# First two panels after a norm worked on chunk by chunk in four PSUM banks, the third panel in the other half of PSUM

## The chip, the cores and the metric

One core of a Trainium2 chip runs the whole program. The metric is the device time of one execution in microseconds (us); a run's time is slightly more than the span between the first and the last instruction that its profile shows. The median of three timed runs of the kernel before is 1440.91 us (1440.76 to 1440.97).

Names used: PE is TensorE's matrix multiplication, PEld its weight load, DVE is VectorE, ACT is ScalarE, POOL is GpSimd, SP is SyncE (here it only issues transfers). PSUM has eight banks per partition; the program calls four of them `PG` and the other four `PX`.

## The reference

Two transformer-like layers in a row on 512 tokens of width 1024, in float32, batch 1, with a norm at the end. Cut to what is computed around the change:

```
# first layer
x  = x + rms_norm(mix @ w_out, attn_post_g)          # x2
h2 = rms_norm(x, ffn_pre_g)
u  = h2 @ w_up                                       # 1024 -> 8192
c  = conv3(u) + conv_b;  g, val = split(c)
x  = x + rms_norm((gelu(g) * val) @ w_down, ffn_post_g)   # x3
# second layer
xn = rms_norm(x, norm_gain)
z  = xn @ w_in                                       # q, c_kv, q_idx, k_idx, w_idx, ...
c_kv  = rms_norm(c_kv);  k_idx = layer_norm(k_idx)
w_idx = w_idx * 8 ** -0.5
# then sparse attention with top-k over an index score, a gated linear recurrence, two projections, a final norm
```

Both attention parts, the recurrence and all other products are computed too; they are not touched by the change.

## The kernel before

Activations are kept transposed: features on the 128 partitions, 512 tokens along the free axis. A tensor of width 1024 is eight chunks of 128 x 512. Every large weight matrix is cut into *panels* of 1024 x 256, one panel giving two output tiles of 128 x 512. There are 100 panels, grouped into stages; `up0` (the first quarter of `w_up`, eight panels) and `in2a` (the first seven panels of the second layer's `w_in`) are the two stages that the change rewrites. `FIRST[name]` is the number of a stage's first panel.

**Three products per panel chunk.** To get float32 precision out of the float32r format, weight and activation are each split into a high part (rounded copy) and a low part (the rest): `WH`, `WL`, `XH`, `XL`. Each product is three matmuls: high x high, high x low, low x high. A panel is 2 tiles x 8 chunks x 3 = 48 matmuls.

**How a panel is fed.** SP loads raw panels into `RAW` (two slots). ACT makes `WH` of panel p+2 in slot p % 2 (`hi`, `hi_ahead`, L699) once `panel_done` says that panel p no longer needs the slot. Then DVE (`lo`, L1123, in `up0`) or POOL (L317, in `in2a`) makes `WL` and raises `w_lo`. So there are two slots of split weights, for two panels. PE (`one_panel`, L324 to L340) waits for `w_lo`, for `evac` (the tile's PSUM banks read out), does the 48 matmuls into two banks of `PG`, and raises `panel_done`. DVE reads the two banks out, multiplied by the norm's factor `R`, and raises `evac`.

**The stages behind a norm.** The norm's gain is put into the activation before the product and its factor `R` (one number per token) after it, when PSUM is read out, so a stage can start before its norm is known. Ahead of `up0` and `in2a` the function `post` (L1343 to L1359) makes the activation chunk by chunk: DVE scales (L1349) and adds the residual (L1353), ACT writes `XH` (L749), DVE writes `XL` (L1357) and raises `x2_split` (or `x3_split`). PE starts the first panel after the first chunk, taking the panel's chunks in the order in which they come (`ready` in `one_panel`). Meanwhile ACT squares the chunks and DVE adds the squares (`add_pairs`, L1100, raising `n3_acc` or `n5_acc`). After the first panel PE sums the squares over the partitions (`mean_square`, L371), ACT turns the sum into `R` by a logarithm and an exponential (`factor`, L732 and L734), and DVE reads the first panel out (L1391 in `up0`, L1444 in `in2a`). `gemm_norm` puts this together.

**What stands in a row on each engine** is the order in which the program writes it; every engine takes its own instructions strictly in that order. On ACT `factor` stands ahead of the first `hi` of the stage, that is, of the third panel's weights. On DVE the read-out of a panel stands ahead of `lo` of the panel two later. In `up0` ACT then does for each panel: `hi`, the first tap of the convolution, the high part of the panel before, and `tanh` of the panel (which waits for DVE's polynomial, `inner`); the next panel's `hi` stands behind that `tanh`.

**Small products in `in2a`.** Between its panels PE does `w_idx` (24 matmuls with 8 columns of weights, L540 to L542, into `PX` bank 0), `kv_sums` (two sums over partitions, L547 into `PX` bank 3 and L549 into bank 1), `ln_sums` (`PX` bank 2) and `turns` (bank 3). `w_idx` needs `WIH` (ACT, L924) and `WIL` (DVE, L1441). DVE scales the result of `w_idx` into `WXT` (L1448, raising `wxt`) after reading out the third panel.

Of the kernel before, what the change touches and what calls it, by code (L numbers as in the profile page):

```python
# [18 lines left out]
F32 = mybir.dt.float32  # L19
F32R = mybir.dt.float32r  # L20
I32 = mybir.dt.int32
ALU = mybir.AluOpType
# [3 lines left out]
P = 128  # L26
# [53 lines left out]
def build(nc, panels, xT, cols_in, lamv_in, wi_in, rgw_in, uk_in, uv_in, outT):  # L80
    spill = nc.dram_tensor("x2_spill", (P, DC, S), F32, kind="Internal").ap()
    with ExitStack() as ctx:
# [152 lines left out]
        def once(name):  # L235

            if name not in named:
                named[name] = sem(name)
            return named[name]
# [81 lines left out]

        @block.tensor
        def _(pe):
            def one_panel(p, s, xh=XH, xl=XL, ready=None):  # L324

                pe.wait_ge(w_lo, p + 1)
                if not (isinstance(p, int) and p < 2):
                    pe.wait_ge(evac, p - 1)
                order = [(m, c) for m in range(2) for c in range(DC)]
                if ready is not None:  # L330
                    order = [(m, c) for c in range(DC) for m in range(2)]
                for m, c in order:
                    if ready is not None and m == 0:
                        pe.wait_ge(ready[0], ready[1] + c + 1)
                    ms = slice(m * P, (m + 1) * P)
                    o = PG[:, 2 * s + m, :]
                    pe.matmul(o, WH[:, s, c, ms], xh[:, c, :], start=(c == 0), stop=False)  # L337
                    pe.matmul(o, WH[:, s, c, ms], xl[:, c, :], start=False, stop=False)  # L338
                    mm = pe.matmul(o, WL[:, s, c, ms], xh[:, c, :], start=False, stop=(c == DC - 1))  # L339
                mm.then_inc(panel_done, 1)  # L340
# [39 lines left out]
            def gemm_norm(name, norm, src, ready, more={}):  # L380


                acc = once(norm + "_acc")
                gemm(name, ready=(once(ready), 0),
                     after={0: lambda: mean_square(norm, [(acc, 1, src[:, 0, :]), (acc, 1, src[:, 1, :])]), **more})

            pe.wait_ge(consts, 3)
            gemm_norm("in1", "n1", SQ1, "x1_split")
# [132 lines left out]
            diff_pv(3)  # L521
            mix_sums(4)
            gemm_sums("out1", "n2", SQY, ready=(once("mix_split"), 0))
            gemm_norm("up0", "n3", SQY, "x2_split")
            gemm("up1")
            for q, nxt in enumerate(["up2", "up3", None, None]):
                pe.wait_ge(once("a_lo"), 8 * (q + 1))
# [7 lines left out]
            def w_idx():  # L535

                pe.wait_ge(once("wi_split"), 2)
                for c in range(DC):
                    o = PX[0:8, 0, :]
                    pe.matmul(o, WIH[:, c, :], XH[:, c, :], start=(c == 0), stop=False)  # L540
                    pe.matmul(o, WIL[:, c, :], XH[:, c, :], start=False, stop=False)
                    mm = pe.matmul(o, WIH[:, c, :], XL[:, c, :], start=False, stop=(c == DC - 1))  # L542
                mm.then_inc(once("wx_ready"), 1)

            def kv_sums():
                pe.wait_ge(evac, FIRST["in2a"][0] + 1)
                pe.matmul(PX[:, 3, :], O128[:], CKV[:, 1, :], start=True, stop=True).then_inc(once("ln_mean"), 1)  # L547
                pe.wait_ge(once("kv_sq"), 1)
                pe.matmul(PX[:, 1, :], O128[:], CSQ[:, 0, :], start=True, stop=True).then_inc(once("kv_sum"), 1)  # L549

            def ln_sums():
                pe.wait_ge(once("ln_sq"), 1)
                pe.matmul(PX[:, 2, :], O128[:], CSQ[:, 1, :], start=True, stop=True).then_inc(once("ln_sum"), 1)

            def turns():
# [2 lines left out]
                for b in range(NB):  # L558
                    mm = pe.transpose(PX[:, 3, b * 8:(b + 1) * 8], WXT[0:8, b * P:(b + 1) * P], IDN[0:8, 0:8])
                mm.then_inc(once("wx_turned"), 1)  # L560
            gemm_norm("in2a", "n5", SQF, "x3_split", {1: w_idx, 2: kv_sums, 3: ln_sums, 4: turns})

            pe.wait_ge(once("idx_split"), 2)
            pe.wait_ge(evac, FIRST["xr"][0])
# [128 lines left out]
        def _(act):  # L693
# [225 lines left out]
            act.dma_start(WIR[:], wi_in).then_inc(loaded_wi, 16)  # L919
            squares("n5", SQF, XT)  # L920
            act.dma_start(spill, XT[:]).then_inc(spilled, 16)
            factor("n5", R[:])
            act.wait_ge(loaded_wi, 16)
            act.activation(WIH[:], WIR[:], ACT.Copy).then_inc(once("wi_hi"), 1)  # L924

            p0 = FIRST["in2a"][0]
            for t in range(7):
# [160 lines left out]
        def _(dve):  # L1088
# [277 lines left out]
            def up(q):  # L1366
                p0 = FIRST[f"up{q}"][0]

                def one(buf, c):
                    return buf[:, q % 2, c, :] if isinstance(c, int) else \  # L1370
                        buf[:, q % 2, bass.ds(c, 1), :].rearrange("p a n -> p (a n)")

                def a_mult(n, b):

                    dve.wait_ge(once("tanh"), n)
                    link(dve.scalar_tensor_tensor(out=Z[:, b, :], in0=Z[:, b, :], scalar=1.0, in1=C[:, b, 0, :],
                                                  op0=ALU.add, op1=ALU.mult))
                    dve.scalar_tensor_tensor(out=Z[:, b, :], in0=Z[:, b, :], scalar=0.5, in1=C[:, b, 1, :],
                                             op0=ALU.mult, op1=ALU.mult).then_inc(once("a_ready"), 1)

                def a_lo(c, n, b):
                    dve.wait_ge(once("a_hi"), n)
                    dve.tensor_tensor(one(AL, c), Z[:, b, :], one(AH, c).bitcast(F32), ALU.subtract)\
                        .then_inc(once("a_lo"), 1)

                def panel(i, b, first):
                    p = i * 2 + (p0 + b)
                    c = i * 2 + b
                    n = c + 8 * q
                    dve.wait_ge(panel_done, p + 1)  # L1390
                    dve.tensor_tensor(U[:, b], psum_of(p0 + b), rr(), ALU.mult).then_inc(evac, 1)  # L1391
                    if not first:
                        a_mult(n, 1 - b)
                    lo((p0 + b) % 2, p + 3)
                    dve.wait_ge(evac, p + 1)
                    dve.wait_ge(once("conv0"), n + 1)
                    for m in range(2):
                        step_(dve.scalar_tensor_tensor(out=C[:, b, m, 1:], in0=U[:, b, m, 0:S - 1], scalar=col("cw1", n + 32 * m),
                                                       in1=C[:, b, m, 1:], op0=ALU.mult, op1=ALU.add))
                    dve.wait_ge(dve_step, step_.n)  # L1400
                    for m in range(2):
                        step_(dve.scalar_tensor_tensor(out=C[:, b, m, 2:], in0=U[:, b, m, 0:S - 2], scalar=col("cw0", n + 32 * m),
                                                       in1=C[:, b, m, 2:], op0=ALU.mult, op1=ALU.add))
                    dve.wait_ge(dve_step, step_.n)
                    link(dve.scalar_tensor_tensor(out=Z[:, b, :], in0=C[:, b, 0, :], scalar=0.044715, in1=C[:, b, 0, :],
                                                  op0=ALU.mult, op1=ALU.mult))
                    dve.scalar_tensor_tensor(out=Z[:, b, :], in0=Z[:, b, :], scalar=1.0, in1=C[:, b, 0, :],  # L1407
                                             op0=ALU.add, op1=ALU.mult).then_inc(once("inner"), 1)
                    if not first:
                        a_lo(c - 1, n, 1 - b)  # L1410

                panel(0, 0, True)
                panel(0, 1, False)
                base, per = step_.n, 12
                with dve.Fori(1, 4) as i:
                    step_.n = i * per + (base - per)
                    panel(i, 0, False)
                    panel(i, 1, False)
                step_.n = base + 3 * per
                a_mult(8 * q + 8, 1)  # L1420
                a_lo(7, 8 * q + 8, 1)

# [8 lines left out]
            evac_sums("dn3", "n4", SQF, add_f)  # L1431
            post("n4", FA, "ffn_post", "x3_new", "x3_hi", "x3_split", "norm2")
            add_pairs("n5", SQF, 3)
            dve.wait_ge(once("n5_r"), 1)


            p0 = FIRST["in2a"][0]
            for t in range(7):
                if t == 1:
                    dve.wait_ge(once("wi_hi"), 1)  # L1440
                    dve.tensor_tensor(WIL[:], WIR[:], WIH[:].bitcast(F32), ALU.subtract).then_inc(once("wi_split"), 2)  # L1441
                dve.wait_ge(panel_done, p0 + t + 1)
                dst = CKV[:] if t == 0 else two(QI, t - 1) if t < 3 else two(QT, t - 3)
                dve.tensor_tensor(dst, psum_of(p0 + t), rr(), ALU.mult).then_inc(evac, 1)  # L1444
                if t == 2:

                    dve.wait_ge(once("wx_ready"), 1)
                    dve.scalar_tensor_tensor(out=WXT[0:8, :], in0=PX[0:8, 0, :], scalar=IDX_HEADS ** -0.5 * HD ** -0.5,  # L1448
                                             in1=R[0:8, :], op0=ALU.mult, op1=ALU.mult).then_inc(once("wxt"), 1)

                    dve.wait_ge(once("ln_mean"), 1)
# [317 lines left out]
```

## Time and profile before

| | |
|---|---|
| median of the timed runs | 1440.91 us |
| profiled execution, its own time | 1442.25 us |
| its span | 1440.5 us |
| PE busy | 1335.8 us, 93% |
| DVE busy | 852.5 us, 59% |
| ACT busy | 587.5 us, 41% |
| POOL busy | 230.6 us, 16% |

Times in the profile count from the start of the span. Busy shares are means over stages with different limits: what a change in one stage is worth is read from the wait that ends last in that stage. Ends of matmuls are modelled; the distance between starts of neighbouring matmuls is the more reliable number. `up0` begins at 291.8 us and `in2a` at 835.7 us.

### The profile page before, as it was taken

How to read it: one execution, taken by the hardware profiler on the slowest of the kernel's cores; microseconds unless marked ns; L12 is line 12 of the kernel's file. 1: busy time of each engine (PE TensorE's matmuls, PEld its weight loads, DVE VectorE, ACT ScalarE, POOL GpSimd, SP SyncE). 2: the span in 40 equal slices, each digit the busy share in tenths (PEclk: the TensorE clock that was granted, in tenths of full speed). 3: DMA queues.
4: the chain of work that ended last, by engine and by line, in shares of the span. 5: the costliest groups of instructions: out<-in, count | busy, mean ns of one | idle time of the engine just before them, and what ended most of it. 6: DMA issues, size and time to landing. Idle time of an engine off the chain costs nothing.

```text
span 1440.5 us, 15851 instructions
## 1 busy us (share of the span) xinstructions
PE 1335.8 (93%) x5842; PEld 1037.0 (72%) x5842; DVE 852.5 (59%) x1410; ACT 587.5 (41%) x859; POOL 230.6 (16%) x185
## 2 busy tenths in 40 slices
PE   6999878889999999999999979999799989999996
PEld 4886535568888888888888657777577855567884
DVE  5118673388888548836873251459999156663242
ACT  5126564353343233323331254224365245655222
POOL 1541011100000000000000314411003431114451
PEclk9998978989999999999999989979899999999998
DMA  5220000302222222322322222402022310001321
GB/s 185 100 104 30 1 30 1 116 30 107 98 88 98 106 88 91 113 87 88 117 88 87 91 91 82 152 34 106 30 88 88 114 63 30 30 30 59 146 88 59
DMA packets 17783, 116.44 MB, mean 81 GB/s; under 512 B 1984, under 2 KB 2240, under 8 KB 4544
## 3 DMA queue, kind: packets, MB, share of 16 engines
q1 hardware_dynamic: 16320, 108.35, 21.3%
q10 hardware_dynamic: 1408, 7.37, 1.3%
q8 instruction: 33, 0.54, 0.2%
q14 instruction: 22, 0.18, 0.0%
HBM read 111.52 MB, written 4.19 MB: 80 GB/s over the span
## 4 chain that ended last, share of the span: by engine, by line
PE 77%; DVE 15%; ACT 4%; issue 2%; DMA 0%; POOL 0%; ACTq 0%; DVEq 0%; SPq 0%
PE PG L337 22%; PE PG L339 22%; PE PG L338 22%; PE PX L612 3%; PE PX L463 2%; PE PG L641 2%; PE PX L651 1%; DVE MD L1483 1%; DVE XC L1509 1%; PE PX L371 1%; DVE MD L1501 1%; DVE WL L1123 1%; DVE SM L1498 1%; DVE XT L1353 1%; ACT WH L699 1%
## 5 line engine op out<-in xcount | busy, mean ns | idle before, releaser
L337 PE MATMUL PG<-XH,WH 128*128 128x512 f32 x1136 | 451.9, 398 | 41.9 <-DVE XL L1357 16.1
L338 PE MATMUL PG<-XL,WH 128*128 128x512 f32 x1136 | 446.9, 393 | 0.0
L339 PE MATMUL PG<-XH,WL 128*128 128x512 f32 x1136 | 446.4, 393 | 0.0
L317 POOL TENSOR_TENSOR WL<-RAW,WH 128x512 fp32r<-128x512 f32 x168 | 226.1, 1377 | 1178.1 <-ACT WH L699 1178.1
L699 ACT ACTIVATE WH<-RAW 128x2048 fp32r<-128x2048 f32 x100 | 191.5, 1915 | 454.1 <-PE PG L339 448.4
L337 PEld LDWEIGHTS PG<-XH,WH 128*128 128x128 f32 x1136 | 216.3, 190 | 95.8 <-issue 37.9
L338 PEld LDWEIGHTS PG<-XL,WH 128*128 128x128 f32 x1136 | 216.4, 191 | 46.3 <-issue 1.7
L339 PEld LDWEIGHTS PG<-XH,WL 128*128 128x128 f32 x1136 | 216.2, 190 | 45.9
L1123 DVE TENSOR_TENSOR WL<-RAW,WH 128x2048 fp32r<-128x2048 f32 x58 | 132.7, 2288 | 19.2 <-ACT WH L699 19.1
L337 PE MATMUL PG<-AH,WH 128*128 128x512 f32 x256 | 99.6, 389 | 0.0
L338 PE MATMUL PG<-AL,WH 128*128 128x512 f32 x256 | 99.6, 389 | 0.0
L339 PE MATMUL PG<-AH,WL 128*128 128x512 f32 x256 | 99.6, 389 | 0.0
L889 ACT ACTIVATE Z<-Z 128x512 f32<-128x512 f32 x32 | 20.3, 633 | 164.7 <-DVE Z L1407 164.7
L1391 DVE TENSOR_TENSOR U<-PG,R 128x1024 f32<-128x1024 f32 x32 | 39.2, 1224 | 53.2 <-PE PG L339 48.4
L338 PEld LDWEIGHTS PG<-AL,WH 128*128 128x128 f32 x256 | 48.0, 188 | 10.0
L337 PEld LDWEIGHTS PG<-AH,WH 128*128 128x128 f32 x256 | 48.0, 188 | 10.0
L339 PEld LDWEIGHTS PG<-AH,WL 128*128 128x128 f32 x256 | 48.0, 188 | 9.9
L1426 DVE TENSOR_TENSOR FA<-PG,FA 128x1024 f32 (+1 forms) x12 | 14.7, 1224 | 64.6 <-PE PG L339 64.6
L337 PE MATMUL PG<-RH,WH 128*128 128x512 f32 x128 | 49.8, 389 | 0.0
L339 PE MATMUL PG<-RH,WL 128*128 128x512 f32 x128 | 49.8, 389 | 0.0
L1213 DVE TENSOR_TENSOR PROJ<-PG,R 128x1024 f32 x8 | 9.8, 1225 | 67.3 <-PE PG L339 63.8
L877 ACT ACTIVATE C<-U,COL 128x512 f32<-128x512 f32 x64 | 48.2, 800 | 0.1
(276 smaller groups left out, 1751.1 us busy)
## 6 DMA issues: line engine op xcount, KB each, us to landing
RAW<-panels SPq DMA_DIRECT2D x100, 1024.0 KB, 4.7
x_spill<-XT ACTq DMA_DIRECT2D x1, 2048.0 KB, 6.3
XT<-x_spill ACTq DMA_DIRECT2D x1, 2048.0 KB, 7.8
outT<-SQ SPq DMA_DIRECT2D x4, 512.0 KB, 3.0
XT<-xT ACTq DMA_DIRECT2D x2, 512.0 KB, 6.9
XT<-xT SPq DMA_DIRECT2D x2, 512.0 KB, 9.4
RGW<-rgw ACTq DMA_DIRECT2D x1, 1024.0 KB, 4.9
UK<-uk ACTq DMA_DIRECT2D x1, 512.0 KB, 5.8
```

The lines of the kernel that those rows point to most:

```text
L317: ins = pool.tensor_tensor(WL[:, s].rearrange("p a b -> p (a b)")[:, piece], RAW[:, s, piece], WH[:, s].rearrange("p a b -> p (a b)")[:, p ...
L337: pe.matmul(o, WH[:, s, c, ms], xh[:, c, :], start=(c == 0), stop=False)
L338: pe.matmul(o, WH[:, s, c, ms], xl[:, c, :], start=False, stop=False)
L339: mm = pe.matmul(o, WL[:, s, c, ms], xh[:, c, :], start=False, stop=(c == DC - 1))
L463: mm = pe.transpose(PX[:, m, kb * P:(kb + 1) * P], src[u % 3][:, m, kb * P:(kb + 1) * P], IDN[:])
L612: mm = pe.matmul(PX[:, 2, :], w[:, s, c, m * P:(m + 1) * P], x[:, c, :], start=(c == 0 and w is WH and x is XH), stop=(c == DC - 1 and w i ...
L641: mm = pe.matmul(PG[:, 2 * (u % 2) + m, 0:n], QT[rows, g, qb * P:(qb + 1) * P], KT[rows, g % 2, 0:n], start=True, stop=True)
L699: act.activation(WH[:, s].rearrange("p a b -> p (a b)"), RAW[:, s, :], ACT.Copy).then_inc(w_hi, 1)
L877: ins = act.activation(C[:, b, m, :], U[:, b, m, :], ACT.Identity, bias=col("cb", k + 32 * m), scale=col("cw2", k + 32 * m))
L889: act.activation(Z[:, b, :], Z[:, b, :], ACT.Tanh, scale=0.7978845608028654).then_inc(once("tanh"), 1)
L1123: dve.tensor_tensor(WL[:, s].rearrange("p a b -> p (a b)"), RAW[:, s, :], WH[:, s].rearrange("p a b -> p (a b)").bitcast(F32), ALU.subtrac ...
L1391: dve.tensor_tensor(U[:, b], psum_of(p0 + b), rr(), ALU.mult).then_inc(evac, 1)
```

## The change

Two stages, `up0` and `in2a`, are run by a new function `gemm_wide`. It begins with `first_two`: each activation chunk is used for panel 0 and panel 1 of the stage (12 matmuls) before the next chunk is waited for; the four sums go to the four banks of `PG`. `panel_done` for panel 0 comes six matmuls ahead of the end, the one for panel 1 at the end. Then follow the sum of squares, in `in2a` also `w_idx`, and `third`: panel 2, into banks 0 and 2 of `PX`. From panel 3 on everything is as before. The weight slots stay two.

In `in2a` the result of `w_idx` moves from `PX` bank 0 to bank 3, which the first of `kv_sums` also uses; so `kv_sums` now waits for `wxt` as well, and `ln_sums` waits for the read-out of panel 2. `WIH` (ACT) and `WIL` (DVE) are made earlier, ahead of the norm's factor. DVE reads panel 2 from `PX`, and in `up0` two loop rounds are written out.

```
+            def first_two(p, ready):
+                pe.wait_ge(w_lo, p + 2)
+                pe.wait_ge(evac, p)
+                for c in range(DC):
+                    pe.wait_ge(ready, c + 1)
+                    for k in range(2):
+                        s = (p + k) % 2
+                        for m in range(2):
+                            ms = slice(m * P, (m + 1) * P)
+                            o = PG[:, 2 * s + m, :]
+                            pe.matmul(o, WH[:, s, c, ms], XH[:, c, :], start=(c == 0), stop=False)
+                            pe.matmul(o, WL[:, s, c, ms], XH[:, c, :], start=False, stop=False)
+                            mm = pe.matmul(o, WH[:, s, c, ms], XL[:, c, :], start=False, stop=(c == DC - 1))
+                        if c == DC - 1:
+                            mm.then_inc(panel_done, 1)
+            def third(p):
+                s = p % 2
+                pe.wait_ge(w_lo, p + 1)
+                for m in range(2):
+                    ms = slice(m * P, (m + 1) * P)
+                    for c in range(DC):
+                        pe.matmul(PX[:, 2 * m, :], WH[:, s, c, ms], XH[:, c, :], start=(c == 0), stop=False)
+                        pe.matmul(PX[:, 2 * m, :], WH[:, s, c, ms], XL[:, c, :], start=False, stop=False)
+                        mm = pe.matmul(PX[:, 2 * m, :], WL[:, s, c, ms], XH[:, c, :], start=False, stop=(c == DC - 1))
+                mm.then_inc(panel_done, 1)
...
+            def gemm_wide(name, norm, src, ready, more={}):
+                p0, n = FIRST[name]
+                acc = once(norm + "_acc")
+                first_two(p0, once(ready))
+                mean_square(norm, [(acc, 1, src[:, 0, :]), (acc, 1, src[:, 1, :])])
+                if 1 in more:
+                    more[1]()
+                third(p0 + 2)
+                if 2 in more:
+                    more[2]()
+                for k in range(3, 5):
+                    one_panel(p0 + k, (p0 + k) % 2)
+                    if k in more:
+                        more[k]()
+                pairs(pe, name, lambda p, k, b, i: one_panel(p, (p0 + 5 + b) % 2), 5)
...
-            gemm_norm("up0", "n3", SQY, "x2_split")
+            gemm_wide("up0", "n3", SQY, "x2_split")
...
-                    o = PX[0:8, 0, :]
+                    o = PX[0:8, 3, :]
...
                 pe.wait_ge(evac, FIRST["in2a"][0] + 1)
+                pe.wait_ge(once("wxt"), 1)
                 pe.matmul(PX[:, 3, :], O128[:], CKV[:, 1, :], start=True, stop=True).then_inc(once("ln_mean"), 1)
...
                 pe.wait_ge(once("ln_sq"), 1)
+                pe.wait_ge(evac, FIRST["in2a"][0] + 3)
...
-            gemm_norm("in2a", "n5", SQF, "x3_split", {1: w_idx, 2: kv_sums, 3: ln_sums, 4: turns})
+            gemm_wide("in2a", "n5", SQF, "x3_split", {1: w_idx, 2: kv_sums, 3: ln_sums, 4: turns})
...
-            factor("n5", R[:])
             act.wait_ge(loaded_wi, 16)
             act.activation(WIH[:], WIR[:], ACT.Copy).then_inc(once("wi_hi"), 1)
+            factor("n5", R[:])
...
-                    dve.tensor_tensor(U[:, b], psum_of(p0 + b), rr(), ALU.mult).then_inc(evac, 1)
+                    dve.tensor_tensor(U[:, b], psum_of(p0 + b) if ps is None else ps, rr(), ALU.mult).then_inc(evac, 1)
...
+                if q == 0:
+                    panel(1, 0, False, PX[:, 0:3:2, :])
+                    panel(1, 1, False)
...
-                dve.tensor_tensor(dst, psum_of(p0 + t), rr(), ALU.mult).then_inc(evac, 1)
+                dve.tensor_tensor(dst, PX[:, 0:3:2, :] if t == 2 else psum_of(p0 + t), rr(), ALU.mult).then_inc(evac, 1)
```

Here is PE's row around the sum of squares in `up0`, before: the last three matmuls of panel 0, the sum of squares (`SQY`), the loop that holds panel 1 and later ones.

```order
L337 MATMUL PG<-XH,WH 128x512
L338 MATMUL PG<-XL,WH 128x512
L339 MATMUL PG<-XH,WL 128x512
L371 MATMUL PX<-SQY,O_124 128x512 [waits n3_acc] x2
L248 UNCONDITIONAL_BRANCH
L248 ISA
L328 REGISTER_ALU [waits w_lo]
L337 MATMUL PG<-XH,WH 128x512 [waits evac]
```

The same place now: the last three matmuls of panel 1 (from `first_two`), the sum of squares (its line is now L400), and panel 2 (L348 to L350).

```order
L335 MATMUL PG<-XH,WH 128x512
L336 MATMUL PG<-XH,WL 128x512
L337 MATMUL PG<-XL,WH 128x512
L400 MATMUL PX<-SQY,O_124 128x512 [waits n3_acc] x2
L348 MATMUL PX<-XH,WH 128x512 [waits w_lo]
L349 MATMUL PX<-XL,WH 128x512
L350 MATMUL PX<-XH,WL 128x512
```

Panel 1's 48 matmuls have moved from behind the sum of squares to a place ahead of it, and what stands directly behind the sum is panel 2 with its wait for `w_lo`.

PE's row at the end of panel 2 in `in2a`, before: the last matmul of the panel, the two sums of `kv_sums`, panel 3.

```order
L339 MATMUL PG<-XH,WL 128x512
L547 MATMUL PX<-CKV,O_126 128x512 [waits evac]
L549 MATMUL PX<-CSQ,O_126 128x512 [waits kv_sq]
L337 MATMUL PG<-XH,WH 128x512 [waits evac,w_lo]
L338 MATMUL PG<-XL,WH 128x512
```

The same place now.

```order
L350 MATMUL PX<-XH,WL 128x512
L594 MATMUL PX<-CKV,O_126 128x512 [waits wxt,evac]
L596 MATMUL PX<-CSQ,O_126 128x512 [waits kv_sq]
L366 MATMUL PG<-XH,WH 128x512 [waits evac,w_lo]
L367 MATMUL PG<-XL,WH 128x512
```

The order of the instructions is the same; the first sum has one more wait, `wxt`, which DVE raises after it has read panel 2 out.

## Rows read from the trace of the kernel before

**Rows 1.** Page, busy time of the engines: us (share of span) x instructions.

```profile
PE 1335.8 (93%) x5842; PEld 1037.0 (72%) x5842; DVE 852.5 (59%) x1410; ACT 587.5 (41%) x859; POOL 230.6 (16%) x185
```

**Rows 2.** Waits of PE, 286 to 860 us: us in total, times, longest us.

```profile
PE PG L337 <- DVE XL L1357: 16.1, 2, 8.1
PE PX L371 <- ACT SQF L726: 2.7, 1, 2.7
PE PX L371 <- DVE SQY L1100: 1.3, 1, 1.3
PE PX L371 <- DVE SQF L1100: 0.6, 1, 0.6
```

**Rows 3.** Timeline, first panel of `up0`: start us, us, engine line op out<-in [idle before].

```profile
290.90 0.74 DVE L1357 SCALAR_TENSOR_TENSOR XL<-XT,COL,XH 128x512 fp32r<-128x512 f32 x1
...
291.79 0.77 PE L337 MATMUL PG<-XH,WH 128*128 128x512 f32 x1 [8.05 <-DVE XL L1357]
...
295.75 0.39 PE L337 MATMUL PG<-XH,WH 128*128 128x512 f32 x1
...
304.75 0.39 PE L339 MATMUL PG<-XH,WL 128*128 128x512 f32 x1
```

**Rows 4.** PE alone, by stretch: length, PE busy (x matmuls), granted clock, DMA share, GB/s.

```profile
291.70:295.70 4.00, 3.91 (x9) 0.50 0.00 0
...
835.60:841.80 6.20, 6.13 (x15) 0.50 0.01 3
...
1031.50:1036.40 4.90, 4.82 (x11) 0.50 0.59 214
1173.90:1179.70 5.80, 5.76 (x15) 0.50 0.55 181
```

**Rows 5.** Timeline, `up0`, from the sum of squares to panel 2.

```profile
306.45 1.98 PE L371 MATMUL PX<-SQY,O 128*128 128x512 f32 x4 [1.30 <-DVE SQY L1100]
...
307.87 0.80 PE L337 MATMUL PG<-XH,WH 128*128 128x512 f32 x1
...
310.47 0.63 ACT L734 ACTIVATE R<-R 128x512 f32<-128x512 f32 x1
...
312.94 2.29 DVE L1123 TENSOR_TENSOR WL<-RAW,WH 128x2048 fp32r<-128x2048 f32 x1 [0.58 <-ACT WH L699]
...
319.17 0.39 PE L337 MATMUL PG<-XH,WH 128*128 128x512 f32 x1
```

**Rows 6.** Timeline, `up0`, the weights of panel 3 on ACT and DVE.

```profile
320.03 1.90 ACT L699 ACTIVATE WH<-RAW 128x2048 fp32r<-128x2048 f32 x1
...
321.96 2.29 DVE L1123 TENSOR_TENSOR WL<-RAW,WH 128x2048 fp32r<-128x2048 f32 x1
```

**Rows 7.** Timeline, `in2a`, from the end of panel 0 to panel 2.

```profile
849.34 0.39 PE L339 MATMUL PG<-XH,WL 128*128 128x512 f32 x1
850.33 1.98 PE L371 MATMUL PX<-SQF,O 128*128 128x512 f32 x4 [0.60 <-DVE SQF L1100]
...
854.89 0.24 ACT L924 ACTIVATE WIH<-WIR 128x64 fp32r<-128x64 f32 x1
...
857.01 5.03 POOL L317 TENSOR_TENSOR WL<-RAW,WH 128x512 fp32r<-128x512 f32 x4 [30.24 <-ACT WH L699]
...
863.04 0.39 PE L540 MATMUL PX<-XH,WIH 128*8 128x512 f32 x1
...
868.57 0.39 PE L337 MATMUL PG<-XH,WH 128*128 128x512 f32 x1
```

**Rows 8.** Timeline, `in2a`, the end of panel 2 and what DVE does after it.

```profile
879.23 0.39 PE L339 MATMUL PG<-XH,WL 128*128 128x512 f32 x1
...
879.65 1.22 DVE L1444 TENSOR_TENSOR QI<-PG,R 128x1024 f32<-128x1024 f32 x1 [15.19 <-PE PG L339]
880.79 0.67 DVE L1448 SCALAR_TENSOR_TENSOR WXT<-PX,R 8x512 f32<-8x512 f32 x1
```

**Rows 9.** Timeline, PE, the first matmul after two idle times elsewhere.

```profile
1031.58 0.79 PE L337 MATMUL PG<-XH,WH 128*128 128x512 f32 x1 [7.76 <-DVE WL L1123]
...
1173.94 0.69 PE L463 MATMUL PX<-IDN,PM 128*128 128x128 f32 x2 [4.64 <-DVE PM L1643]
```

More of the change, by code:

```diff
@@ L1384, in a_lo, with panel @@
                         .then_inc(once("a_lo"), 1)
-                def panel(i, b, first):
+                def panel(i, b, first, ps=None):
                     p = i * 2 + (p0 + b)
@@ L1413, in up @@
                 panel(0, 1, False)
-                base, per = step_.n, 12
-                with dve.Fori(1, 4) as i:
-                    step_.n = i * per + (base - per)
+                if q == 0:
+                    panel(1, 0, False, PX[:, 0:3:2, :])
+                    panel(1, 1, False)
+                base, per, done = step_.n, 12, 2 if q == 0 else 1
+                with dve.Fori(done, 4) as i:
+                    step_.n = i * per + (base - done * per)
                     panel(i, 0, False)
                     panel(i, 1, False)
-                step_.n = base + 3 * per
+                step_.n = base + (4 - done) * per
                 a_mult(8 * q + 8, 1)
@@ L1433, in _ @@
             add_pairs("n5", SQF, 3)
+            dve.wait_ge(once("wi_hi"), 1)
+            dve.tensor_tensor(WIL[:], WIR[:], WIH[:].bitcast(F32), ALU.subtract).then_inc(once("wi_split"), 2)
             dve.wait_ge(once("n5_r"), 1)
@@ L1438, in _ @@
             for t in range(7):
-                if t == 1:
-                    dve.wait_ge(once("wi_hi"), 1)
-                    dve.tensor_tensor(WIL[:], WIR[:], WIH[:].bitcast(F32), ALU.subtract).then_inc(once("wi_split"), 2)
                 dve.wait_ge(panel_done, p0 + t + 1)
                 dst = CKV[:] if t == 0 else two(QI, t - 1) if t < 3 else two(QT, t - 3)
-                dve.tensor_tensor(dst, psum_of(p0 + t), rr(), ALU.mult).then_inc(evac, 1)
+                dve.tensor_tensor(dst, PX[:, 0:3:2, :] if t == 2 else psum_of(p0 + t), rr(), ALU.mult).then_inc(evac, 1)
                 if t == 2:
                     dve.wait_ge(once("wx_ready"), 1)
-                    dve.scalar_tensor_tensor(out=WXT[0:8, :], in0=PX[0:8, 0, :], scalar=IDX_HEADS ** -0.5 * HD ** -0.5,
+                    dve.scalar_tensor_tensor(out=WXT[0:8, :], in0=PX[0:8, 3, :], scalar=IDX_HEADS ** -0.5 * HD ** -0.5,
                                              in1=R[0:8, :], op0=ALU.mult, op1=ALU.mult).then_inc(once("wxt"), 1)
```

## The prediction

> **What bounds the kernel now.** First the engines' shares: PE is busy 93% of the span, no other engine over 59% (PEld is PE's own weight load, beside its matmuls) [rows 1]. So a stretch is worth what it costs PE, and the next view is what PE waits for between 286 us (ahead of `up0`) and 860 us (inside `in2a`). There are four kinds of wait [rows 2]: for the first activation chunk behind a norm (twice, 16.1 us together) and 2.7 us for a sum ahead of `in2a`, both of which the change leaves alone; 1.3 us for the sum of squares in `up0`, 0.6 us for it in `in2a`. In between PE never waits, so whatever the change adds or takes in these two places reaches the end of the program unshortened. What is to be had is small: 1.3 + 0.6 us, and whatever panel 0 of `up0` loses waiting for chunks.
>
> How much is that last part? At full clock neighbouring matmuls start (879.23 − 868.57) / 47 = 0.2268 us apart [rows 7, 8]. In `up0` 38 steps after the clock rose, 295.75 to 304.75, took 9.00 us in place of 8.62 [rows 3]: 0.4 us. In `in2a` PE is still behind the chunks, since its clock was low longer (15 matmuls against 9 in the rows at 0.50 [rows 4]). Together 2.3 us.
>
> **The pair of panels.** 96 matmuls now run before the sum of squares. In `up0` the first starts as before, at 291.79, since it needs the same chunk. Nine run at the low clock (granted 0.50, the 1.2 GHz level [rows 4]), the tenth starts at 295.75 [rows 3], and the other 87 need 87 x 0.2268 = 19.73 us: the sum of squares starts at A = 315.48. With 12 matmuls (2.7 us) to a chunk PE no longer overtakes the chunks, so the 0.4 us goes, and the squares have been ready since 306.45 [rows 5], so the 1.3 us goes too. In `in2a` 48 more matmuls follow the one at 849.34: A = 849.34 + 0.23 + 48 x 0.2268 = 860.46. The order of the three products inside a chunk and the turn through four banks I cost at nothing: the nearest row is panel 0 of before, which already changes between two banks every three matmuls and ran at full clock. Its bound from above is the rival on banks below; a gain is excluded, since no step there is shorter than 0.2268.
>
> **The third panel in `up0`: the new wait.** There are only two weight slots, and both hold the pair until its end. More important is what ACT and DVE do: `hi` of panel 2 stands on ACT behind `factor`, `factor` needs the sum of squares, and `lo` stands on DVE behind the read-out, which needs `R`. So panel 2's weights are a fixed chain behind the sum, not behind `panel_done`. Before, this chain lay beside panel 1: the sum started at 306.45, the exponential at 310.47, `lo` ran from 312.94 to 315.23 [rows 5], that is 8.78 us from sum to weights, while PE was at panel 1 until 319.17. Now panel 1 is over when the chain starts. PE restarts about 0.15 us after what it waits for (`XL` ends at 291.64, PE starts at 291.79 [rows 3]). Panel 2 so starts at 315.48 + 8.78 + 0.15 = 324.4 against 319.17 before: **+5.2 us** net, with the gain of the pair already in it. The sum itself holds PE 1.42 us (306.45 to 307.87 [rows 5]), so PE idles from 316.9 to 324.4, 7.5 us.
>
> Idle of that length lets the clock fall here: after 7.76 us PE came back at 1031.58 [rows 9] and ran 11 matmuls at granted 0.50, in 4.84 us [rows 4]; at full clock 11 x 0.2268 = 2.49, so the price is 2.35 us. The two stage starts give the ends of the range: 9 steps in 3.96 us (1.9 too many) and 14 steps in 6.1 us (2.9 too many) [rows 3, 4]. I take the middle one, the row most like it: **+2.35 us**.
>
> Is more late after that? `hi` of panel 3 stands behind `tanh` of panel 0; it started 13.6 us after the sum and its `lo` ended 17.8 us after it [rows 5, 6]. Counted from 315.48 that is 333.3, and panel 2 ends at 324.4 + 10.9 = 335.3, or 337.6 at the lower clock: hidden, with 2 us to spare. If that cover were gone, it would cost PE microsecond for microsecond.
>
> **The third panel in `in2a`.** The same chain with POOL at its end: sum at 850.33, `WL` from 857.01 to 862.04 [rows 7], 11.71 us. The move of `WIH` ahead of `factor` takes 0.24 us or less off it [rows 7]; it now stands where ACT waits anyway. I take 11.6. PE has work in that time: the sum (1.42) and `w_idx` (863.04 to 868.57, 5.53 us [rows 7]), so it is done at 867.4 and panel 2 starts at 860.46 + 11.6 + 0.15 = 872.2 against 868.57: **+3.6 us**, with 4.8 us idle.
>
> After 4.64 us of idle at 1173.94 PE ran at granted 0.50 until 1179.7 [rows 4, 9], so I let the clock fall here too, at the same 2.35 us (the work around that row was sparser than here, so its bounds are 0 and 2.9): **+2.35 us**. The Trainium skill ("TensorE: Matmul & The Clock Gate", Part 1 on the clock gate) says that the gate's observation runs freely and is not restarted by the program; by that, an idle time of this size may fall so that the clock holds. The row fell, but it is one row; by the page the term may be zero.
>
> **The wait for `wxt`.** Before, the first of `kv_sums` followed the last matmul of panel 2 at the usual 0.23 us. Now DVE must first read panel 2 out and scale `WXT`: from the last matmul at 879.23 to the read-out is 0.42, `WXT` ends at 880.79 + 0.67 = 881.46 [rows 8], so 2.23 + 0.15 us, less 0.23: **+2.15 us**. Behind this instruction on PE stand panel 3 and all that follows. The read-out from banks 0 and 2 of `PX` is not in the trace; the same amount from two neighbouring banks took 1.22 [rows 8], and two instructions of half its size some 1.34 by `WXT`'s 0.67, so 0 to 0.1 more; I take 0. It is no cheaper, for it moves the same elements. The new wait of `ln_sums` and the written-out loop rounds cost nothing: panel 3 covers the first, DVE's idle time the second.
>
> **Sum.** 5.2 + 2.35 + 3.6 + 2.35 + 2.15 = 15.65 us. The profiled execution took 1442.25 us (1.3 above the median), so that one would come to 1457.9, and the median to 1440.91 + 15.65 = **1456.6 us**.
>
> **Rivals.**
> - *The clock holds in `in2a`.* Then its 2.35 goes: 1454.2. For it: one row only, and sparser work after it. Against it: that row idled less.
> - *No third-panel wait (the other side, not slower).* If panel 2's weights were there when PE is done with the sum, panel 2 would start 2.3 us earlier in `up0` (316.9 against 319.17) and 1.2 earlier in `in2a` (867.4 against 868.57); less the 2.15 for `wxt` the time would be 1439.6, not slower. It decides at `w_lo` for panel 2: before 316.9 in `up0`. For it: `panel_done` of panel 0 comes six matmuls before the pair's end. Against it: ACT's place behind `factor`, and 8.78 us that rows show.
> - *A second late panel in `up0`.* DVE now gets panels 0 and 1 together, and needed 9.0 us from one `lo` to the next before [rows 5, 6]. If its chain runs over 2 us later than worked out, panel 3 or 4 waits as well: some 2 us more, 1458.6. Against it: the margin above, and panel 2 itself is late, which gives DVE time.
> - *The turn through four banks holds the clock down.* At the low level matmuls stand 3.96 / 9 = 0.44 us apart [rows 3, 4], so the 87 and 81 full-speed steps of the two pairs would cost 0.21 us more each, 36 us together: 1492. Against it: panel 0 of before rose to full clock while changing banks. The Trainium skill (same page, "A second HAM failure mode: psum-queue depth-cycling") tells of a kernel whose cycling through banks did this; the rows of panel 0 do not show it.
>
> **How the numbers follow.** Forecast with both clock terms 57%; clock holds in `in2a` 26%; second late panel 9%; no third-panel wait 4%; banks 2%; something not seen 2%. About 0.2% of the time, 2.9 us, is what a measurement of this kernel can tell from no change, so faster means below 1438.0 and slower above 1443.8. The whole known gain is 2.3 us, so faster has 1% (the unseen), the same 5%, slower 94%. The likeliest case's terms reach from 12.9 (1.9 for the first clock, 0 for the second) to 16.8 (2.9 each), 1453.8 to 1457.7; with the second late panel, and 2 us for what the low clock does to later stretches, the range is 1451.5 to 1460.
>
> **What would show it.** In the new trace: the sum of squares of `up0` near 315.5 and the one of `in2a` about 10 us behind the old place after the shift of `up0`; PE idle behind them until DVE's `WL` (7.5 us) and POOL's `WL` (4.8 us); granted clock 0.50 after each; the first of `kv_sums` waiting about 2.2 us for DVE's `WXT`; no wait of PE for weights at panels 3 and 4. I am wrong if panel 2's first matmul follows the sum without a gap, or if PE is late again further on.

## The result and the profile after

The changed kernel takes 1455.7 us (median of five runs, 1454.39 to 1457.0), the kernel before 1440.91 us (five runs): a ratio of 1.0101, 95% interval 1.009 to 1.0112. The forecast was 1456.6. The profiled execution took 1455.02 us, its span is 1453.2 us; PE runs as many instructions as in [rows 1], 5842, so the added time is not added work: it is idle time and matmuls at a lower clock.

```profile
PE 1334.8 (92%) x5842; PEld 1037.9 (71%) x5842; DVE 851.5 (59%) x1410; ACT 587.5 (40%) x859; POOL 230.4 (16%) x185
```

What PE waits for between 286 and 880 us of the changed kernel (engine line, releaser: us in total, times, longest). The lines answer to [rows 2].

```profile
PE PG L335 <- DVE XL L1405: 16.1, 2, 8.1
PE PX L348 <- DVE WL L1171: 6.8, 1, 6.8
PE PX L348 <- POOL WL L317: 4.0, 1, 4.0
PE PX L400 <- ACT SQF L774: 2.7, 1, 2.7
```

The two waits for the sum of squares (`SQY` 1.3, `SQF` 0.6) are gone, as the change meant. Two longer ones stand in their place, both at L348, the first matmul of panel 2: for DVE's `WL` in `up0`, for POOL's `WL` in `in2a`. A third shows when the stretch from 889 to 900 us is asked:

```profile
PE PX L594 <- DVE WXT L1498: 2.0, 1, 2.0
```

The timeline of `up0` in the changed kernel answers to [rows 3, 5] (start us, us, engine line op, out<-in, idle before).

```profile
289.45 0.76 PE L335 MATMUL PG<-XH,WH 128*128 128x512 f32 x1 [8.06 <-DVE XL L1405]
...
313.30 1.88 PE L400 MATMUL PX<-SQY,O 128*128 128x512 f32 x4
...
317.21 0.63 ACT L782 ACTIVATE R<-R 128x512 f32<-128x512 f32 x1
...
317.75 1.89 ACT L747 ACTIVATE WH<-RAW 128x2048 fp32r<-128x2048 f32 x1
...
319.67 2.29 DVE L1171 TENSOR_TENSOR WL<-RAW,WH 128x2048 fp32r<-128x2048 f32 x1 [0.57 <-ACT WH L747]
...
322.02 0.79 PE L348 MATMUL PX<-XH,WH 128*128 128x512 f32 x1 [6.84 <-DVE WL L1171]
...
335.74 0.39 PE L366 MATMUL PG<-XH,WH 128*128 128x512 f32 x1
```

Executions differ by some us in the parts ahead of `up0` (it begins at 289.45 us here, at 291.79 before), so distances are counted from the stage's first matmul. The sum of squares follows it after 23.85 us without a gap; from there the chain runs as it did in [rows 5]: exponential, `WH`, `WL`, and panel 2 starts 8.72 us after the sum. That is 32.57 us after the stage's start, against 319.17 − 291.79 = 27.38 before: 5.2 us later. Panel 3 starts at 46.29 us; before it was 27.38 + 48 x 0.2268 = 38.27. So 2.8 us more went in panel 2 itself.

`in2a` in the changed kernel, to be read against [rows 7, 8]:

```profile
841.49 0.76 PE L335 MATMUL PG<-XH,WH 128*128 128x512 f32 x1 [8.05 <-DVE XL L1405]
...
865.78 1.88 PE L400 MATMUL PX<-SQF,O 128*128 128x512 f32 x4
867.09 0.80 PE L586 MATMUL PX<-XH,WIH 128*8 128x512 f32 x1
...
877.22 0.68 PE L348 MATMUL PX<-XH,WH 128*128 128x512 f32 x1 [4.02 <-POOL WL L317]
...
889.60 0.39 PE L350 MATMUL PX<-XH,WL 128*128 128x512 f32 x1
891.98 1.10 PE L594 MATMUL PX<-CKV,O 128*128 128x512 f32 x2 [1.99 <-DVE WXT L1498]
```

Panel 2 starts 35.73 us after the stage's first matmul (868.57 − 835.67 = 32.90 before), its last matmul 48.11 us after it (43.56 before), and the first of `kv_sums` 2.38 us behind that in place of 0.23.

PE alone, by stretch (length, PE busy and matmuls, granted clock, DMA share, GB/s), answers to [rows 4]:

```profile
322.00:327.80 5.80, 5.78 (x14) 0.50 0.49 181
841.40:846.70 5.30, 5.21 (x12) 0.50 0.00 0
877.20:880.80 3.60, 3.58 (x9) 0.53 0.69 225
```

Both panels that waited then ran their first matmuls at or near half the clock (granted 0.50 and 0.53); the stretch at 841.4 is the start of `in2a`. The losses add up: 5.2 (panel 2 of `up0` late) + 2.8 (its slow matmuls) + 2.8 (panel 2 of `in2a` late) + 1.7 (its slow matmuls: 4.55 − 2.83) + 2.15 (`wxt`) = 14.7 us; the medians differ by 14.8, with an interval of 13.0 to 16.1. The two profiled spans differ by only 12.8, mainly because the changed one reached `up0` 2.3 us sooner; so the terms are shown by the distances inside the stages, and the agreement to a tenth is chance.

### The profile page after: what moved, and what is told of

Read it like the earlier page. It is cut to its first block, busy times and chain, and to the rows that moved or that the text cites. A ratio compares the mean times of both kernels' runs of the same rounds, so it can differ in the third digit from the quotient of the medians.

```text
span 1453.2 us, 15812 instructions
## 1 busy us (share of the span) xinstructions
PE 1334.8 (92%) x5842; PEld 1037.9 (71%) x5842; DVE 851.5 (59%) x1410; ACT 587.5 (40%) x859; POOL 230.4 (16%) x185
## 4 chain that ended last, share of the span: by engine, by line
PE 78%; DVE 14%; ACT 4%; issue 2%; POOL 1%; DMA 0%; DVEq 0%; ACTq 0%; SPq 0%
PE PG L366 21%; PE PG L368 20%; PE PG L367 20%; PE PX L660 3%; PE PX L509 2%; PE PG L689 2%; PE PX L699 1%; PE PG L335 1%; DVE MD L1533 1%; PE PG L336 1%; PE PG L337 1%; DVE WL L1171 1%; DVE XC L1559 1%; DVE MD L1551 1%; PE PX L400 1%
## 5 line engine op out<-in xcount | busy, mean ns | idle before, releaser
L366 PE MATMUL PG<-XH,WH 128*128 128x512 f32 x1040 | 411.7, 396 | 25.1 <-DVE XL L1160 13.2
L367 PE MATMUL PG<-XL,WH 128*128 128x512 f32 x1040 | 407.7, 392 | 0.0
L368 PE MATMUL PG<-XH,WL 128*128 128x512 f32 x1040 | 407.6, 392 | 0.0
L366 PEld LDWEIGHTS PG<-XH,WH 128*128 128x128 f32 x1040 | 197.2, 190 | 71.0 <-issue 18.0
L367 PEld LDWEIGHTS PG<-XL,WH 128*128 128x128 f32 x1040 | 197.3, 190 | 42.1 <-issue 1.4
L368 PEld LDWEIGHTS PG<-XH,WL 128*128 128x128 f32 x1040 | 197.0, 189 | 41.7
L1477 DVE TENSOR_TENSOR FA<-PG,FA 128x1024 f32 (+1 forms) x12 | 14.7, 1224 | 64.6 <-PE PG L368 64.6
```

## Experiments

All times are medians; on the chip of the first four runs the kernel before took 1440.93 us (15 runs, 1439.2 to 1443.51), on that of the last three 1441.98 us (17 runs, 1439.04 to 1443.43). Two or three microseconds between kernels are therefore read from the stages' own timelines, not from the medians alone.

Two distances help in that. From panel 3 of `up0` to the sum of squares ahead of `in2a` PE took 494.22 us in eight of the nine profiled kernels, the one before and the changed one among them (495.97 with the weights first, explained there). That sum itself, four matmuls behind an idle time of 2.74 or 2.75 us that no edit touches, took 3.3 to 3.7 us in five of them and 1.98 or 1.99 us in four (each stage alone, the early mean, the pair without its waits). Here it is in the changed kernel and with the early mean:

```profile
829.97 3.47 PE L400 MATMUL PX<-SQF,O 128*128 128x512 f32 x4 [2.74 <-ACT SQF L774]
...
832.38 1.98 PE L400 MATMUL PX<-SQF,O 128*128 128x512 f32 x4 [2.74 <-ACT SQF L774]
```

So a profile can gain or lose 1.4 to 1.7 us there that has nothing to do with its edit.

**Each stage alone.** The first kernel has the pair in `up0` and the old `in2a`, the second the reverse.

```
-            gemm_wide("in2a", "n5", SQF, "x3_split", {1: w_idx, 2: kv_sums, 3: ln_sums, 4: turns})
+            gemm_norm("in2a", "n5", SQF, "x3_split", {1: w_idx, 2: kv_sums, 3: ln_sums, 4: turns})
...   (with in2a's PSUM banks, waits and the places of WIH and WIL as before)
```

> The pair and the third panel in PX in up0 alone; in2a is worked as before. Theory (the third panel waits for weights that are split only behind the norm's factor, and the idle time lets PE's clock fall): panel 3 of up0 starts 46.3 us after the stage's first matmul (38.3 before), in2a as before, so 1440.9 + 8.0 = 1448.9. Rival (the pair's turn through four banks, or the other half of PSUM, costs something everywhere it is used, and the wait is partly made good later): anything between 1443 and 1447, with the loss not ending at panel 3.

```
-            gemm_wide("up0", "n3", SQY, "x2_split")
+            gemm_norm("up0", "n3", SQY, "x2_split")
...   (with up0's loop rounds on DVE as before)
```

> The same in in2a alone; up0 is worked as before. Theory: the wait for POOL's low weights, the clock after it and the wait for wxt come to 6.8 us at the start of panel 3, so 1447.7, and the two single-stage losses add up to the whole. Rival (the losses are not independent, or wxt's wait is absorbed later in the stage): 1443 to 1446.

Measured: 1447.55 us for `up0` alone (ratio 1.0049, interval 1.0035 to 1.0063) and 1448.37 us for `in2a` alone (1.0048, 1.0034 to 1.0062). That is 6.6 and 7.4 us, together 14.0 of the 14.8: within the scatter the two stages lose independently. For `up0` alone the median lies between the theory's 1448.9 and the upper end of the rival, 1447; the trace decides. Panel 3 of `up0` started 45.80 us after the stage's first matmul, 0.5 earlier than in the changed kernel and 7.5 later than before, and nothing is lost or made good behind it (494.22 us to the next sum, as before). With `in2a` alone the first matmul behind the stage's panels comes 7.2 us later than before (99.94 us after the stage's first one, 92.71 before).

**The wait filled with matmuls.** The added matmuls write a PSUM bank that panel 2 overwrites.

```
+                for _ in range(fill):        # 30 in up0, 17 in in2a
+                    pe.matmul(PX[:, 0, :], XH[:, 0, 0:P], XH[:, 1, :], start=True, stop=True)
                 third(p0 + 2)
```

> The changed kernel, with matmuls whose result nothing reads put ahead of the third panel's wait: 30 in up0 (6.8 us), 17 in in2a (3.9 us), so that PE is busy while it waits for the weights. Theory (the slow matmuls at the third panel come from the idle time): the third panel starts when it did, granted clock stays at 1.00 there, and the time falls by the two clock terms, 2.8 + 1.7 = 4.5 us, to 1451.2. Rival (the wait itself is all, the slow matmuls there are chance or come from the other PSUM half): no change, 1455.7; if the added matmuls delay the third panel, slower.

Measured: 1454.82 us (1451.66 to 1455.37), 0.9 below the changed kernel where 4.5 were expected. The total does not decide; the trace of the stages does. PE alone, by stretch:

```profile
316.80:325.50 8.70, 8.70 (x35) 1.00 0.00 0
325.50:336.00 10.50, 10.50 (x47) 1.00 0.32 108
...
878.20:890.00 11.80, 11.20 (x48) 1.00 0.49 179
892.00:895.40 3.40, 3.40 (x7) 0.50 0.00 0
```

and in its timeline panel 2 of `up0` and the start of panel 3:

```profile
316.83 1.88 PE L400 MATMUL PX<-SQY,O 128*128 128x512 f32 x4
...
325.56 0.50 PE L348 MATMUL PX<-XH,WH 128*128 128x512 f32 x1
...
336.60 0.39 PE L366 MATMUL PG<-XH,WH 128*128 128x512 f32 x1
```

With PE busy through the wait the clock stays at 1.00, panel 2 starts at the same distance from the sum (8.73 us) and lasts 11.04 us in place of 13.72. So the slow matmuls at panel 2 come from the idle time: 2.7 us in `up0`. What took much of it back is seen too. In `in2a` panel 2 was over 1.5 us earlier than in the changed kernel, but after the wait for `wxt` this execution ran 7 matmuls at 0.50 (892.0 to 895.4), which the changed kernel did not, and the first matmul behind the stage's panels came 99.70 us after its first one (99.45 in the changed kernel): nothing was won there. In `up0` 0.74 us was lost ahead of the sum (24.59 us after the first matmul in place of 23.85), as more matmuls ran slow at the stage's start, so panel 3 came 1.9 us earlier and not 2.7. So this execution won 1.9 us in `up0` and lost 0.25 in `in2a`; whether the median's 0.9 differs from that by more than scatter is not shown.

**The third panel's weights first.** ACT makes `WH` of panel 2 ahead of the factor in both stages; in `up0` DVE makes `WL` ahead of the read-out.

```
             squares("n3", SQY, XT)
+            hi_ahead(FIRST["up0"][0])
             factor("n3", R[:])
...
             add_pairs("n3", SQY, 3)
+            lo(FIRST["up0"][0] % 2, FIRST["up0"][0] + 3)
             dve.wait_ge(once("n3_r"), 1)
...
+            hi_ahead(FIRST["in2a"][0])
             factor("n5", R[:])
...   (and no longer at their old places)
```

> The changed kernel, with the third panel's weights taken out of the chain behind the norm: ACT makes its high part ahead of the factor, DVE (up0) makes the low part ahead of the read-out. Theory: in up0 the third panel starts about 3.5 us after the sum of squares in place of 8.7, in in2a right behind w_idx (7.0 in place of 11.4), no fall of the clock; panel 3 of up0 then waits some 2 us for its own weights, which still stand behind the tanh. Time 1455.7 - 5.8 - 6.1 = 1443.8. Rival (four banks or the other half of PSUM cost the time, the weights only happen to be late): 1450 or more.

Measured: 1443.82 us (ratio 1.0025, interval 1.0015 to 1.0034); the rival's 1450 is out. What PE still waits for there, besides the chunks and the sum ahead of `in2a`:

```profile
PE PG L366 <- DVE WL L1175: 2.5, 1, 2.5
PE PX L594 <- DVE WXT L1504: 2.0, 1, 2.0
PE PX L348 <- DVE WL L1175: 1.3, 1, 1.3
```

Panel 2 of `up0` starts 3.13 us after the sum (8.72 in the changed kernel), and panel 2 of `in2a` has no wait at all: it starts 31.66 us after the stage's first matmul, 1.24 earlier than in the kernel before. Order alone, with the same two slots and the same banks, takes back 11.9 of the 14.8 us by the medians. That the theory's 1443.8 was met to the tenth is luck: in the trace `up0` is still 4.2 us behind the kernel before at the end of panel 3, where the theory left 2.2, and `in2a` 1.0 behind its panels, so by the stages 9.6 us came back. The new first line is panel 3 of `up0`, whose `hi` still stands behind `tanh`: a wait of 2.5 us and, which the theory did not have, 1.7 us of slow matmuls behind it.

**Panel 0 over early.** The pair's chunks in another order: three chunks for both panels, then all of panel 0, then all of panel 1.

```
-                for c in range(DC):
-                    pe.wait_ge(ready, c + 1)
-                    for k in range(2):
+                for c, k in [(c, k) for c in range(3) for k in range(2)] + [(c, k) for k in range(2) for c in range(3, DC)]:
+                    if k == 0:
+                        pe.wait_ge(ready, c + 1)
...   (the matmuls of a chunk as before)
```

> The changed kernel, with the pair's chunks in another order: three chunks for both panels, then the rest of panel 0, then the rest of panel 1. panel_done of panel 0 so comes 30 matmuls (6.8 us) ahead of the pair's end in place of 6; the sum of squares stays behind the pair, and ACT's and VectorE's order is unchanged. Theory (the third panel's weights hang on the sum of squares, since they are split behind the factor): third panel 8.7 us (up0) and 11.4 us (in2a) after the sum as before, no change, 1455.7. Rival (they hang on the slots that the pair holds to its end): the weights come some 5 us earlier in each stage, 1445 to 1449.

Measured: 1455.31 us (1453.42 to 1456.06). Its `up0`:

```profile
313.05 1.88 PE L400 MATMUL PX<-SQY,O 128*128 128x512 f32 x4
...
317.50 1.89 ACT L747 ACTIVATE WH<-RAW 128x2048 fp32r<-128x2048 f32 x1
...
319.42 2.29 DVE L1171 TENSOR_TENSOR WL<-RAW,WH 128x2048 fp32r<-128x2048 f32 x1 [0.58 <-ACT WH L747]
...
321.77 0.79 PE L348 MATMUL PX<-XH,WH 128*128 128x512 f32 x1 [6.85 <-DVE WL L1171]
```

The slot of panel 0 was free 30 matmuls (6.8 us) before the sum, and ACT still began `WH` 4.45 us after the sum, as in the changed kernel (317.75 − 313.30). In `in2a` panel 2 came 11.45 us after the sum (11.44 in the changed kernel). The weights hang on the factor ahead of them in ACT's row, not on the slot. An earlier `panel_done` alone is worth nothing here.

**The mean ahead of the third panel.** The first of `kv_sums` writes `PX` bank 1 and stands in PE's idle time ahead of panel 2; DVE uses it right after panel 1's read-out.

```
                 mm.then_inc(once("wx_ready"), 1)
+                pe.wait_ge(evac, FIRST["in2a"][0] + 1)
+                pe.matmul(PX[:, 1, :], O128[:], CKV[:, 1, :], start=True, stop=True).then_inc(once("ln_mean"), 1)
...
             def kv_sums():
-                pe.wait_ge(evac, FIRST["in2a"][0] + 1)
-                pe.wait_ge(once("wxt"), 1)
-                pe.matmul(PX[:, 3, :], O128[:], CKV[:, 1, :], start=True, stop=True).then_inc(once("ln_mean"), 1)
+                pe.wait_ge(once("ln_x"), 1)
...   (on DVE the subtraction stands behind panel 1's read-out; panel 2 is read out in two halves)
```

> The changed kernel, with the wait for wxt taken away: the first of kv_sums (its result goes to PX bank 1) is put ahead of the third panel, where PE waits for weights anyway, and VectorE subtracts it right after panel 1's read-out; the third panel is read out in two halves. Theory: the third panel of in2a starts as before, panel 3 follows it after one sum, 49.3 us after the stage's first matmul in place of 51.9: 1455.7 - 2.6 = 1453.1. Rival (the wait for wxt is absorbed by a later wait of the stage): the end of the stage does not move, 1455.7.

Measured: 1450.95 us (ratio 1.0063, interval 1.0051 to 1.0075), 4.75 below the changed kernel. In its `in2a` the wait is gone, and panel 3 starts 48.83 us after the stage's first matmul (842.41) in place of 51.87, 3.0 us earlier:

```profile
890.56 0.39 PE L350 MATMUL PX<-XH,WL 128*128 128x512 f32 x1
890.79 1.02 PE L596 MATMUL PX<-CSQ,O 128*128 128x512 f32 x2
891.24 0.80 PE L366 MATMUL PG<-XH,WH 128*128 128x512 f32 x1
```

The first matmul behind the stage's panels moves as much (96.44 us after the stage's first one, 99.45 in the changed kernel), so the wait for `wxt` was on the path in full: 2.15 us, and 0.9 for the sum that now stands in PE's idle time. Of the other 1.7 us of the medians' difference this profile shows 1.5 in the sum ahead of `in2a` (1.98 us in place of 3.47), which the edit does not touch; how long that sum took in the other executions is not recorded.

**The pair without its waits.** From the kernel before: three chunks for both panels, the rest of panel 0, the sum of squares, the rest of panel 1; panel 2 stays in `PG`, `w_idx` and `kv_sums` keep their banks; in `up0` panel 2's weights come first, as in the experiment above.

```
+                        mm.then_inc(panel_done, 1)
+                        if k == 0:
+                            between()          # mean_square
...
-            gemm_norm("up0", "n3", SQY, "x2_split")
+            gemm_skew("up0", "n3", SQY, "x2_split")
...
-            gemm_norm("in2a", "n5", SQF, "x3_split", {1: w_idx, 2: kv_sums, 3: ln_sums, 4: turns})
+            gemm_skew("in2a", "n5", SQF, "x3_split", {1: w_idx, 2: kv_sums, 3: ln_sums, 4: turns})
```

> From the kernel before: only the first three chunks are worked for both panels, then the rest of panel 0, then the sum of squares, then the rest of panel 1; the third panel is as before, in PG. In up0 the high and low parts of panel 2 are made ahead of the factor and the read-out. So panel 0 is over early and the norm's factor is no later than before, while PE has no gap for chunks or for the sum. Theory: panel 2 of up0 starts 25.1 us after the stage's first matmul (27.4 before), w_idx of in2a 26.1 (27.4 before), no wait for weights: 1440.9 - 2.3 - 1.25 = 1437.4. Rival (four banks in turn, or two panels at once, cost something of their own, or VectorE's later start makes a later panel wait): 1440.9 or more.

Measured: 1439.24 us against 1441.98 for the kernel before on the same chip, ratio 0.9981, interval 0.9969 to 0.9993: faster than both kernels, and 2.7 us faster than the kernel before where 3.5 were expected. All that PE waits for between 284 and 900 us:

```profile
PE PG L335 <- DVE XL L1393: 16.1, 2, 8.1
PE PX L390 <- ACT SQF L760: 2.7, 1, 2.7
```

and the order in `up0`, the sum of squares ahead of `R`, `WL` of panel 2 ahead of the read-out, panel 2 without a gap:

```profile
308.56 1.88 PE L390 MATMUL PX<-SQY,O 128*128 128x512 f32 x4
...
317.13 0.39 PE L356 MATMUL PG<-XH,WH 128*128 128x512 f32 x1
```

```profile
310.70 2.29 DVE L1159 TENSOR_TENSOR WL<-RAW,WH 128x2048 fp32r<-128x2048 f32 x1 [4.62 <-ACT WH L733]
314.65 1.22 DVE L1428 TENSOR_TENSOR U<-PG,R 128x1024 f32<-128x1024 f32 x1 [1.65 <-ACT R L768]
```

Panel 2 starts 25.64 us after the stage's first matmul (291.49) in place of 27.38, and `w_idx` of `in2a` 26.51 us in place of 27.37: 1.7 and 0.9 us, together 2.6 of the 2.7. (This profile also had the short sum ahead of `in2a`, so its span alone would not show it.) The rival's price for four banks in turn and two panels at once does not appear: PE waits for no weights and no read-out.

## Why the prediction was right, point by point

The mechanism came as forecast: the gain of the pair, the chain behind the sum of squares laid bare, the low clock after the two idle times ahead of panel 2, the wait for `wxt`. That the total was met to 0.9 us is in part luck: panel 2 of `in2a` was costed 0.8 us too high, one clock term 0.5 too low and the other 0.6 too high, and the interval of the measured loss is 3 us wide.

- *Panel 2's weights are a chain behind the sum of squares.* Predicted 8.78 + 0.15 us from the sum to panel 2 in `up0`, measured 8.72; panel 2 32.6 us after the stage's start, measured 32.57 (the sum itself came 0.16 us later than worked out, which nearly cancels the 0.2). That the chain starts at the sum, and not where the slots come free, is shown from both sides: by panel 0 over early (no change) and by the weights first (3.13 us).
- *`in2a`.* Predicted 3.6 us late, measured 2.8. Here the size was off: the sum came 24.29 us after the stage's start, not 24.79, since 12 and not 14 matmuls ran at the low clock, and the chain behind it took 11.44 in place of 11.75.
- *The clock after the idle time.* Two terms of 2.35 us were predicted; 2.8 and 1.7 were measured. Their sum was right to 0.2 us, neither alone. The filled wait shows the cause for both. The doubt about `in2a` did not come true: the clock fell there in all four traces with such a wait (4.0 us in three, 3.2 with the early mean) and no filling. How long it stays low is not fixed: the same wait of 8.05 us ahead of `up0` was followed by 9 matmuls at 0.50 in the kernel before [rows 4] and by 14 with the early mean (line below). With this agrees what the Trainium skill states ("TensorE: Matmul & The Clock Gate", Part 1 on the clock gate): the gate's observation runs freely and does not start anew with the program.

```profile
292.20:298.00 5.80, 5.72 (x14) 0.50 0.01 3
```

- *`wxt`.* Predicted 2.15, measured 2.15 (2.38 less 0.23), and shown by its removal.
- *What was costed at nothing.* Four banks in turn: behind its slow start the pair of `up0` ran 86 steps in 19.52 us, 0.2270 each (0.2268 predicted), at granted clock 1.00. `PX` as a target: panel 2 at full clock took 11.04 us there with the wait filled, 48 x 0.2268 = 10.89 in `PG` before. The reading of panel 2 from `PX` took 1.23 us in both stages. For the written-out rounds no trace shows a cost.
- *The rivals.* No wait at panel 2: refuted by the trace, and shown to be a matter of order by the weights first. A second late panel: not in the changed kernel, where `WL` of panel 3 was done at 330.98, 4.8 us before panel 3; it came when panel 2 was made early (2.5 us). The 2 us that the range allowed for slow stretches further on are not seen either: 494.22 us from panel 3 to the next sum, as before. Banks: refuted by the steps above.
- *Open.* The medians of the filled wait (0.9 us won in place of 4.5) and of the early mean (4.75 in place of 2.6) are explained by one profile each: the first lost its gain in `in2a` again to slow matmuls behind the wait for `wxt`, the second had the short sum ahead of `in2a`. Whether the other executions went the same way is not shown.

## What to carry to other kernels

Before making a stretch of work longer so that it has no gaps, list what hangs on its end: here a sum, a factor, two read-outs and the next weights stood behind it, and the gaps removed (2.3 us) were smaller than the cover lost (panel 1, under which that chain had run). Where a few slots feed a pipeline, ask not only when a slot comes free but what stands ahead of the refill in the refilling engines' rows; here that alone decided. Take only as much of the work together as the gaps need (three chunks of eight), and put what others wait for between its halves.

## What the runs showed of the hardware that was not expected

- Idle times of 2.0 us on PE had no fixed consequence: after the one ahead of `kv_sums` the changed kernel went on at 1.00, the kernel with the filled wait ran at 0.50 from 892.0 to 895.4 us. After 2.5 us ahead of panel 3 of `up0` (weights first) the clock was 0.63 on the mean of the next 4.6 us:

```profile
329.80:334.40 4.60, 4.51 (x13) 0.63 0.62 228
```

- The same idle time in the same place of the program had no fixed consequence either. After 2.74 us ahead of the sum before `in2a` the four matmuls ran at 0.56 on the mean in the changed kernel and at 1.00 with the early mean:

```profile
829.90:833.40 3.50, 3.43 (x4) 0.56 0.00 0
...
832.30:834.40 2.10, 1.98 (x4) 1.00 0.00 0
```

- With the same instructions ahead of it, the first matmul of `up0` came 289.2 to 292.4 us into the span in the nine profiled kernels. A change of two or three microseconds in a late stage is lost in that unless distances inside the stage are compared.
